# Two of the three weight sums of a fast down product, made on GpSimd instead of VectorE

**Profiler page.** One profiled execution on the slowest core, in us unless ns is written; L12 is line 12 of the kernel. 1 busy time (PEld: TensorE's weight loads), 2 busy tenths in 40 slices (PEclk: granted clock), 3 DMA queues, 4 the chain that ended last, 5 costly groups with the idle time before them and its releaser, 6 DMA issues.

```text
span 1644.4 us, 21147 instructions
## 1 busy us (share of the span) xinstructions
PE 1619.5 (98%) x7872; PEld 1309.0 (80%) x7872; DVE 1225.9 (75%) x1476; ACT 850.4 (52%) x1062; POOL 291.6 (18%) x429
## 2 busy tenths in 40 slices
PE   6999999999999999999999999999999999999999
PEld 3776788887778888788888878888888888888887
DVE  3898778897777664766978775678667978866686
ACT  3436654435575443645656554454544647564453
POOL 0001000000002240134303002450044204003350
PEclk9999999999999999999999999999999999999999
DMA  9784398897548876577565428766676664337661
GB/s 351 240 291 166 108 317 280 310 359 254 203 124 270 272 249 204 174 224 232 193 190 175 129 86 246 219 196 221 200 215 212 212 193 163 106 128 234 214 211 52
DMA packets 250295, 346.22 MB, mean 211 GB/s; under 512 B 16160, under 2 KB 197124, under 8 KB 250192
## 3 DMA queue, kind: packets, MB, share of 16 engines
q1 hardware_dynamic: 236288, 323.00, 59.7%
q0 software_dynamic: 11472, 17.34, 4.5%
q10 hardware_dynamic: 2432, 4.51, 0.8%
HBM read 329.32 MB, written 1.05 MB: 201 GB/s over the span
## 4 chain that ended last, share of the span: by engine, by line
PE 90%; DVE 5%; ACT 3%; DMA 1%; issue 1%; SPq 0%; DVEq 0%; ACTq 0%
PE bank L491 21%; PE bank L493 21%; PE bank L492 21%; PE bank L898 5%; PE bank L899 5%; PE bank L903 5%; DMA raw<-in_ada_w 1%; PE bank L846 1%; PE bank L1411 1%; PE bank L1412 1%; PE bank L1414 1%; DVE lo L2057 1%; PE bank L1219 1%; PE bank L517 0%; DVE ST L2419 0%
## 5 line engine op out<-in xcount | busy, mean ns | idle before, releaser
L2057 DVE TENSOR_TENSOR lo<-raw,hi 128x2048 fp32r<-128x2048 f32 x230 | 527.8, 2298 | 194.4 <-ACT hi L1467 194.2
L1467 ACT ACTIVATE hi<-raw 128x2048 fp32r<-128x2048 f32 x242 | 461.9, 1913 | 248.1 <-PE bank L493 173.0
L491 PE MATMUL bank<-hi,XTh 128*128 128x512 f32 (+1 forms) x1424 | 558.8, 392 | 1.6 <-DVE XTl L2214 1.2
L493 PE MATMUL bank<-hi,XTl 128*128 128x512 f32 (+1 forms) x1424 | 551.4, 387 | 0.0
L492 PE MATMUL bank<-lo,XTh 128*128 128x512 f32 (+1 forms) x1424 | 550.9, 387 | 0.0
L491 PEld LDWEIGHTS bank<-hi,XTh 128*128 128x128 f32 x1424 | 267.4, 188 | 65.7 <-issue 12.3
L493 PEld LDWEIGHTS bank<-hi,XTl 128*128 128x128 f32 x1424 | 267.4, 188 | 55.3
L492 PEld LDWEIGHTS bank<-lo,XTh 128*128 128x128 f32 x1424 | 267.6, 188 | 53.8 <-issue 1.0
L3151 POOL DMA_DIRECT2D HTR<-BLK x320 | 192.4, 609 | 626.5 <-DVE BLK L2645 586.5
L898 PE MATMUL bank<-hi,HTh 128*128 128x512 f32 x400 | 156.6, 392 | 0.0
L899 PE MATMUL bank<-lo,HTh 128*128 128x512 f32 x400 | 155.7, 389 | 0.0
(11 more groups left out here) (420 smaller groups left out, 1860.1 us busy)
## 6 DMA issues: line engine op xcount, KB each, us to landing
raw<-in_ffn_w_in SPq DMA_DIRECT2D x176, 512.0 KB, 4.9
raw<-in_ffn_w SPq DMA_DIRECT2D x132, 512.0 KB, 5.0
raw<-in_ada_w SPq DMA_DIRECT2D x96, 512.0 KB, 5.4
raw<-in_ffn_w_out SPq DMA_DIRECT2D x88, 512.0 KB, 4.1
raw<-in_w_mix_in SPq DMA_DIRECT2D x52, 512.0 KB, 4.6
raw<-in_od_pw_w SPq DMA_DIRECT2D x24, 512.0 KB, 5.7
HTR<-BLK POOLq DMA_DIRECT2D x240, 48.0 KB, 4.0
raw<-in_ev_w_in SPq DMA_DIRECT2D x20, 512.0 KB, 9.5
```

Of the source, the lines that this page charges most:

```text
L491: pe.matmul(dst, xh, wh, start=start, stop=False)
L493: return pe.matmul(dst, xl, wh, start=False, stop=stop)
L1467: act.activation(hi[r][:, :], raw[g % RAW][:, :], ACT.Copy).then_inc(*up("hi", d))
L2057: dve.tensor_tensor(lo[r][:, :], raw[g % RAW][:, :], hi[r][:, :].bitcast(F32), ALU.subtract).then_inc(*up("lo", d))
```

**Timings so far.**

- median of three runs: 1645.88 us
- profiled execution, its own time: 1645.73 us
- its span: 1644.4 us
- PE (TensorE matmul) busy: 1619.5 us, 98%
- DVE (VectorE) busy: 1225.9 us, 75%
- ACT (ScalarE) busy: 850.4 us, 52%
- POOL (GpSimd) busy: 291.6 us, 18%
- granted TensorE clock: 1.0 of full speed
- chain that ended last: PE 90%, DVE 5%, ACT 3%, DMA 1%, issue 1%

**Reference program.**

```python
def swiglu(h, w1, w3, w2):
    return (jax.nn.silu(h @ w1) * (h @ w3)) @ w2

def swiglu_2(h, w_in, w_out):
    gate, up = jnp.split(h @ w_in, 2, axis=-1)
    return (jax.nn.silu(gate) * up) @ w_out

def second_block(x, ...):
    ...
    for l in range(DEPTH):
        x = x + 0.5 * swiglu_2(rms_norm(x, ffn1_norm[l]), ffn1_w_in[l], ffn1_w_out[l])
        ...
        x = x + 0.5 * swiglu_2(rms_norm(x, ffn2_norm[l]), ffn2_w_in[l], ffn2_w_out[l])
    return x
```

**Change tried.** For the second to fourth changed slab of each of the four stages (i = 1, 2, 3), VectorE makes only the first sum (128x1024). The second and third (128x512 each, the third from the second) are made by GpSimd, in a new function that stands behind `move_blocks` in its program. ScalarE's high half and the loads that take the raw buffer over wait for GpSimd's semaphore mark. The first changed slab (i = 0) stays as it was.

```diff
-    "hg_decays": "hg_dec hg_tail s_part s_sum",
+    "hg_decays": "hg_dec hg_tail s_part s_sum t_pool",
...
             def weights_high(f, d, i):
-                act.wait_ge(*at("t_sum", (f, i)))
+                act.wait_ge(*(at("t_pool", (f, i)) if i else at("t_sum", (f, i))))
...
                                   w[:, 0:D].rearrange("p (k n) -> p k n", k=2), ALU.subtract).then_inc(*up("t_part", (f, i, 0)))
+                if i:
+                    return
                 dve.wait_ge(*at("t_part", (f, i, 0)))
...
+            def later_sums(p, i):
+
+                f, g = FFNS[p], dense[first[f"down{p + 1}"] + FASTS[i]]
+                w = raw[g % RAW]
+                pool.wait_ge(*at(f"landed{g % RAW}", (g, 1)))
+                pool.wait_ge(*at("t_part", (f, i, 0)))
+                pool.tensor_tensor(TR[:, D:D + 512], w[:, D + 512:SLAB], TR[:, 0:512], ALU.subtract).then_inc(
+                    *up("t_pool", (f, i, 1)))
+                pool.wait_ge(*at("t_pool", (f, i, 1)))
+                pool.tensor_tensor(TR[:, D + 512:SLAB], w[:, D:D + 512], TR[:, D:D + 512], ALU.subtract).then_inc(
+                    *up("t_pool", (f, i)))
...
                 move_blocks(3 * l + 3)
+                for i in range(1, len(FASTS)):
+                    later_sums(3 * l + 3, i)
                 pool.wait_ge(*at("used", first[f"down{3 * l + 4}"] + FASTS[-1]))
...
                 move_blocks(3 * l + 5)
+                for i in range(1, len(FASTS)):
+                    later_sums(3 * l + 5, i)
...
                         if freed in fast_at:
-                            sp.wait_ge(*at("t_sum", fast_at[freed]))
+                            sp.wait_ge(*at("t_pool" if fast_at[freed][1] else "t_sum", fast_at[freed]))
```

**Forecast.** The prediction took TensorE as the bound, with no idle time where the change acts. A stage loses 1.7 + 2 x 2.2 = 6.1 us, four stages 24, giving 1670 us, 8 times in 10 between 1656 and 1681.

**Outcome.** Run time went up by 1.2%.

The changed kernel takes 1666.03 us (median of 4 runs, 1666.02 to 1666.2), the kernel before 1646.0 us beside it: a ratio of 1.0122, with a 95% interval of 1.0110 to 1.0134. That is 20.0 us slower. The profiled spans say the same, 1664.7 against 1644.4 us, at a granted clock of 1.0 in both.

The account below looks back on a forecast made before the run.

Parts of the forecast that it names:

- the ring: From the second changed slab's low half on, one turn to the next low half takes 12.0 to 12.7 us; TensorE needs 10.2.
- The late start: Second changed slab: GpSimd's sums begin behind its block moves, TensorE 1.2 us late in the first stage, 2.1 in the last.
- the slower sums: Second changed slab: GpSimd takes 1.1 us for each of two sums that took VectorE 0.69 us.
- The VectorE time set free: Two sums of 0.69 us leave VectorE twelve times, 16.6 us of busy time that TensorE hardly waits for.
- the sum: Loss per stage, 1.7 + 2 x 2.2 = 6.1 us, over four stages 24 us.
- The rival for 1644 us: GpSimd's sums slip between VectorE's operations at 1.04 us each, ring 9.8 us, 2.0 us of waits end; no own chance.
- the share of the second changed slab: Loss at the second changed slab, 1.7 us in each of the four stages.
- The other term: Loss at each of the third and fourth changed slabs, about 2.2 us, twice per stage.
- the hold: In one turn of the third and fourth slabs, a VectorE split in GpSimd's way adds 2.3 to 3.0 us.

**Why the prediction was right, and where its terms were off.**

The kernel went from 1646.0 to 1666.03 us. The forecast was 1670 us, between 1656 and 1681, and slower with a chance of 0.91.

- **The cause.** GpSimd's two sums and VectorE's operations hold each other off, and that makes the ring through the single buffer of weight sums (low half of the sums, split of the next changed slab's weights, first sum, two GpSimd sums, high half, low half) 12.2 us long where TensorE needs 10.2. That held as predicted (12.0 to 12.7). It is shown: with the 2048-column VectorE splits that meet the sums cut to 64 columns, and the other low halves of these slabs left unmade, the changed kernel took 1652.67 us, 13.4 us less, while the same cut in the kernel before changed nothing (1645.85 us). Held off, a GpSimd sum of 1.29 us became 3.21 us, and a VectorE split of 2.29 us became 3.38 us. The Trainium skill, page "SBUF — State Buffer", section "SBUF: two separate sides", has the exclusive lock between the two engines, and the trace agrees with it in these two times.
- **The late start and the slower sums.** The forecast put the sums of the second changed slab behind GpSimd's block moves, and TensorE 1.2 us late in the first stage and 2.1 us in the last. The weight loader's gaps were 0.90 us and 1.98 us. With these sums back on VectorE the kernel took 1655.0 us, and with the splits cut short as well 1645.74 us, the time of before. Putting them back gains twice: their own gap goes, and the slack that they leave (1.8 us in three stages, 2.4 us in the last) takes up most or all of the first overlong ring. The late start alone would not have made the gap in the first stage: GpSimd began about 2.3 us later than VectorE had, and its two sums took 3.0 us in place of 1.4; without these 1.6 us, more than the gap of 0.90, TensorE would by this estimate not have waited there, and some 0.3 us of the 1.98 in the last stage. No run took the late start and the slower sums apart.
- **The VectorE time set free is worth nothing.** The forecast gave the 16.6 us of sums taken off VectorE no value, as TensorE had waited only 2.0 us for these halves. Taking VectorE work out of the kernel before, by the shortened splits alone, changed nothing (1645.85 us). And the time was not free at all: VectorE's busy time rose by 6.2 us, as 22.8 us were added to its other operations. That half of the holding off, VectorE kept waiting by GpSimd, was not in the sum.
- **The rival for 1644 us**, that GpSimd's sums slip in between VectorE's operations at 1.04 us each, failed on both counts: a sum of 128x512 with two full inputs took 1.28 us at best, not the 1.04 us of an operation of the same output size that reads a broadcast column, and it did not slip in. Its ring of 9.8 us also comes to 9.6 by the forecast's own terms, which changes nothing, as both are under 10.2.
- **Sizes.** The sum gave 24 us and the kernel lost 20.0. The term that was furthest off is the share of the second changed slab, 1.7 us in each stage: it was the middle of 1.2 us for the first and 2.1 us for the last stage, taken for all four. The first stage's gap was 0.90 us, the two stages between are like the first (0.90 and 0.94 us), and a gap costs a bit less than its length, as the weight loader runs ahead of the matmuls: in the first stage six matmul intervals took 2.14 us in place of 1.36, 0.78 us for a gap of 0.90. That is about 3 x 0.78 + 1.9 = 4.2 us and not 6.8. The other term, 2.2 us for each of the third and fourth slabs, is 2.0 us (12.20 - 10.2), 16 us in all and not 17.6. Within it, each sum alone takes 1.3 us instead of the 1.1 reckoned with, and the hold is at the low end of the 2.3 to 3.0 us, as the two sums took 4.9 us together, of which 2.3 are holding. So these two errors cancel in part, and that the ring came out so close is partly luck.

**What to carry to other kernels.**

Before work goes from VectorE to GpSimd, look at what VectorE does in the time in which GpSimd would run: each elementwise operation there that reads two SBUF tensors, as all those that were held off here do, is to be added to GpSimd's time, and GpSimd's to VectorE's, as if both were on one engine. Operations of VectorE with one such input were not tried. With a single buffer between three engines, go round the ring and compare it with what the bounding engine takes for one turn; slack in one turn is carried to the next, so the first moved piece can cost more, or less, than its share. That VectorE is 75% busy does not mean that relieving it pays in a kernel bound by TensorE. TensorE had waited 2.0 us for the halves of these sums, so about 2.0 us were the most to be won on this path.

**What was not expected of the hardware.**

The holding off did not depend on the size of the operation that waits: a VectorE subtraction of 64 columns took 1.31 us behind a GpSimd sum and 0.22 us without one, and one of 2048 columns 3.38 and 2.29 us, both 1.09 us longer. When both engines have work, they often take turns, one operation each: in the changed kernel, a GpSimd sum, the VectorE split and the second GpSimd sum ended at 812.02, 814.17 and 815.31 us. With the second slab's sums back on VectorE, though, GpSimd's first sum of the third slab lay behind two VectorE operations in a row and took 3.81 us, in all four stages. This timeline of GpSimd and the one of VectorE below it show it in the first stage:

```profile
807.81 3.81 POOL L3146 TENSOR_TENSOR TR<-raw,TR 128x512 f32<-128x512 f32 x1 [7.72 <-DVE TR L2066]
811.70 1.29 POOL L3149 TENSOR_TENSOR TR<-raw,TR 128x512 f32<-128x512 f32 x1
```

```profile
807.58 0.68 DVE L2217 TENSOR_TENSOR HTl<-HTR,HTh 128x512 fp32r<-128x512 f32 x1
808.18 2.28 DVE L2057 TENSOR_TENSOR lo<-raw,hi 128x2048 fp32r<-128x2048 f32 x1
```

There the VectorE operations ran at their full speed. The sum had started 0.2 us after the first of the two operations, and so it had in the changed kernel (810.41 after 810.19), where it went ahead of the split. Who comes first when both are ready was not isolated and stays open.
